# Mixture-of-experts step: the last round's rows kept on chip, the sums of the others loaded before it ends, experts picked by rank

### Which function is being tuned?

```python
probs = softmax(ht @ w_router)                         # 640 tokens x 16 experts
sel = probs + b_router
grp_score = top_k(sel.reshape(-1, 4, 4), 2)[0].sum(-1) # the two best of each group of four
best = argmax(grp_score, axis=-1)
_, idx = top_k(where(in_grp, sel, -inf), 2)            # two experts of the best group
w = take_along_axis(probs, idx); w = w / w.sum()
gu = einsum('td,edf->tef', hb, moe_w_gu)               # each token by its two experts
act = silu(g_) * u_ * gate
moe = einsum('tef,efd->td', act, moe_w_down)
x = x + gt2 * moe
y = rmsnorm(x, final_g)
```

### Which lines change?

The rows of round 13 are not added in memory. DVE writes them to `kept_row` on chip. From the slot table comes a one-hot matrix of those 128 slots against the 640 tokens (`kept_of`), and after the round PE multiplies it with the kept rows, which puts them in token order (`total`); DVE adds that to the sums of rounds 0 to 12, which SP loads once row 12 is added and gate_up(12) is done. The end of a tile is shared: DVE scales the lower half, ACT and POOL the upper. Round 12's down product goes ahead of gate_up(13), with products that nobody reads (`repeated`) in the gaps.

The picks come from a rank: in each group of four every score is compared with every other (tables of 128x320); the three short steps that settle the best group stay. The one-hot rows of the main table come in three parts, pairs 0 and 1, 2 to 5, 6 to 9; the chain from `excess` to `over_base` moves behind them. Tables for the fixed rounds are made first, those for overflow later: DVE makes them behind the main ones, PE multiplies them between the first two rounds, and the decisions on overflow stand behind the first round on DVE. The overflow rounds are asked for after the fixed ones, in one block. The down loads of the first pair both wait for the rows.

```diff
@@ all_tiles
-                if i >= ALWAYS:
-                    if_used(eng, over_used(), i, lambda: step(i))
-                else:
-                    step(i)
-            run(0, SINGLES, each)
-            if_used(eng, over_used(), SINGLES, lambda: run(SINGLES, CAP, lambda i, step: step(i)))
+                step(i)
+            run(0, ALWAYS, each)
+            if_used(eng, over_used(), ALWAYS, lambda: run(ALWAYS, SINGLES, each))
+            if_used(eng, over_used(), SINGLES, lambda: run(SINGLES, CAP, each))
@@ post_loads (SP)
+            sp.wait_ge(*at("pe_did", ("gu", ALWAYS - 2)))
             sp.wait_ge(*at("tile_added"))
             for t in range(NT):
-                sp.dma_start(x1[:, t, :], sum_dram[t * P:(t + 1) * P, :])...
+                sp.dma_start(comb_rows[t], sum_dram[t * P:(t + 1) * P, :])...
             for t in range(NT):
                 sp.wait_ge(*at("dve_did", ("out", t)))
+                sp.wait_ge(*at("pool_did", ("out", t)))
@@ pair_loads (SP)
-                    if i == 0 and l == 1:
+                    if i == 0 and l == 0:
                         for r in range(2):
                             sp.wait_ge(*at(f"rows_landed{r}", r))
@@ post_pool
-                if i >= ALWAYS - 1:
+                if i >= ALWAYS - KEPT - 1:
                     pool.wait_ge(*at("row_added", i))
                     pool.sem_inc(*up("tile_added", i))
-            pool.wait_ge(*at("dve_did", "tokens"))
+            pool.wait_ge(*at("dve_did", "main_tokens"))
...
+            for t in range(NT):
+                pool.wait_ge(*at("act_did", ("out_half", t)))
+                g.tensor_tensor(comb_rows[t][:, 512:D], comb_rows[t][:, 512:D], bc_row[:, 512:D], ALU.mult)...
@@ post_act
+            a.activation(rstd[:, 2, 0:1], eps[:, 0:1], ACT.Abs_reciprocal_sqrt)...
             for t in range(NT):
-                act.wait_ge(*at(PICKS[t]))
+                act.wait_ge(*at("dve_did", ("sum", t)))
...
+                a.activation(comb_rows[t][:, 512:D], comb_rows[t][:, 512:D], ACT.Copy, scale=rstd[:, 1, t:t + 1])...
@@ post_dve, picking (first_max is gone)
+            v.memset(prod[:, 0:NEXP], 0.0)...
+            v.tensor_tensor(ties, others, ours, ALU.is_equal)...
...
+            v.tensor_tensor(ties, ties, earlier_wins..., ALU.mult)...
             v.tensor_reduce(gs, pairs, AX.X, ALU.max)...
+            v.tensor_tensor(beats, others, ours, ALU.is_gt)...
+            v.tensor_reduce(rmax, gs, AX.X, ALU.max)...
+            v.tensor_tensor(beats, beats, ties, ALU.add)...
+            v.tensor_tensor(gp, gs, bc(rmax, 4), ALU.is_equal)...
+            v.tensor_reduce(rank..., beats, AX.X, ALU.add)...
...
+            picked(prod[:, NEXP:], 2.0, ALU.is_lt, "picks")
+            for k in range(2):
+                picked(picks[:, k * NT * NEXP:(k + 1) * NT * NEXP], float(k), ALU.is_equal, "pick")
@@ post_dve, places
+            v.tensor_reduce(of_pick, w3, AX.X, ALU.add)...
...
+            tables(0, ALWAYS, round_i, "main")
+            for first, end in IN_ROW_PARTS:
+                rows(in_row, place_i, first, end, "in_row")
...
+            main = slot_tables(ps[5], 0, ALWAYS, "main")
+            tables(ALWAYS, CAP, over_round_i, "over")
+            rows(over_row, over_place_i, 0, 2 * NT, "over_row")
+            slot_rest(ps[5], 0, ALWAYS, *main, "main")
@@ dve_tiles
+                if first == 0:
+                    overflow()
                 for i in range(first, end):
+                    if i == ALWAYS - 2:
+                        call(i, gate_rows)
+                        call(i, down_half)
...
+            def total(t):
+                dve.wait_ge(*at(PICKS[t]))
+                for hf in range(2):
+                    dve.wait_ge(*at("pe_did", ("total", t) if hf else ("total_half", t)))
+                    cs = slice(hf * 512, (hf + 1) * 512)
+                    v.tensor_tensor(comb_rows[t][:, cs], comb_rows[t][:, cs], ps[TOTAL_BANKS[t][hf]][:, :], ALU.add)...
...
+            total(0)
             for t in range(NT):
+                if t + 1 < NT:
+                    total(t + 1)
+                scaled(t)
@@ pe_tiles
                 call(first + 1, turn_h)
+                if first == 0:
+                    pe.wait_ge(*at("dve_did", ("over_row", 0)))
+                    slot_table(ps[7], ALWAYS, CAP, over_row, "over")
                 call(first, turn_act)
                 for i in range(first, end):
+                    if i == ALWAYS - 2:
+                        call(i, down)
                     if i + 1 < end:
                         call(i + 1, gate_up)
                     if i + 2 < end:
                         call(i + 2, turn_h)
+                    if i == ALWAYS - 2:
+                        repeated(8)
                     if i + 1 < end:
                         call(i + 1, turn_act)
-                    call(i, down)
+                    if i == ALWAYS - 2:
+                        repeated(4)
+                    else:
+                        call(i, down)
...
+            repeated(5)
+            pe.wait_ge(*at("dve_did", ("down", CAP - 1)))
+            for t in range(NT):
+                if t == NT - 1:
+                    pe.wait_ge(*at("dve_did", ("sum", 0)))
+                for hf in range(2):
+                    x = T_.matmul(ps[TOTAL_BANKS[t][hf]][:, :], kept_of[j][:, t * P:(t + 1) * P], kept_row[:, j, hf * 512:(hf + 1) * 512], ...)
```

More of the change, by code:

```diff
@@ L1806, in post_dve @@
-            v.tensor_tensor(prod, pick1, pick2, ALU.add).then_inc(*did("picks"))
+            v.tensor_reduce(rmax, gs, AX.X, ALU.max).then_inc(*did("group_max"))
+            after("beats")
+            after("earlier_ties")
+            v.tensor_tensor(beats, beats, ties, ALU.add).then_inc(*did("beaten"))
+            after("group_max")
+            v.tensor_tensor(gp, gs, bc(rmax, 4), ALU.is_equal).then_inc(*did("group_ties"))
+            after("beaten")
+            v.tensor_reduce(rank.rearrange("p (x j) -> p x j", j=4), beats, AX.X, ALU.add).then_inc(*did("rank"))
@@ new lines, in post_dve @@
+            after("of_expert")
+            v.tensor_tensor(w3[:, 0:2], picks.rearrange("p (s e) -> p s e", e=NEXP).unsqueeze(1).to_broadcast([P, 2, 2 * NT, NEXP]),
+                            of_expert.unsqueeze(2).to_broadcast([P, 2, 2 * NT, NEXP]), ALU.mult).then_inc(*did("pick_prod"))
+            after("pick_prod")
+            after("pos_prod")
+            v.tensor_reduce(of_pick, w3, AX.X, ALU.add).then_inc(*did("of_pick"))
+            after("of_pick")
+            at_pos = of_pick[:, 2, :]
@@ new lines, in post_dve @@
+            v.scalar_tensor_tensor(main_code, is_over, float(P * ALWAYS), main_code, ALU.mult, ALU.add).then_inc(*did("main_kept"))
+            after("main_kept")
+            after("in_half")
+            v.scalar_tensor_tensor(code_i, main_code, float(SLOT_BASE[0]), in_half_i, ALU.add, ALU.subtract).then_inc(*did("code"))
+            after("code")
+            v.tensor_scalar(round_i, code_i, 32768 - P, None, ALU.bitwise_and).then_inc(*did("round"))
+            v.tensor_scalar(place_i, code_i, P - 1, None, ALU.bitwise_and).then_inc(*did("place"))
@@ new lines, in post_dve, with tables @@
+            after("round")
+            def tables(first, end, rounds, key):
+                s2 = in_tile[:, :, 0, first:end]
+                v.tensor_tensor(s2, first_slot[:, first:end].unsqueeze(1).to_broadcast([P, 2 * NT, end - first]), bc(rounds, end - first),
+                                ALU.is_equal).then_inc(*did(key + "_in_tile"))
+                after(key + "_in_tile")
+                v.tensor_tensor(in_tile[:, :, 1, first:end], s2, bc(gates, end - first), ALU.mult).then_inc(*did(key + "_gate_in_tile"))
+                after(key + "_gate_in_tile")
+                v.tensor_tensor(s2, s2, bc(tokid1, end - first), ALU.mult).then_inc(*did(key + "_token_in_tile"))
@@ L2048, in post_pe, with slot_table @@
             pe.wait_ge(*at("pool_did", "consts"))
-            T_.matmul(ps[3][:, 0:NT * NEXP], earlier, prod, start=True, stop=True)
-            T_.matmul(ps[3][:, NT * NEXP:2 * NT * NEXP], ones, prod.rearrange("p (t e) -> p e t", t=NT), start=True, stop=True).then_inc(*did("counts"))
-            pe.wait_ge(*at("dve_did", "in_row"))
-            for s in range(2 * NT):
-                x = T_.matmul(ps[5][:, 0:2 * CAP], in_row[:, s * P:(s + 1) * P], in_tile[:, s, :, :].rearrange("p w i -> p (w i)"),
-                              start=(s == 0), stop=(s == 2 * NT - 1))
-            x.then_inc(*did("slot_tokens"))
+            T_.matmul(ps[3][:, 0:NT * NEXP], earlier, prod[:, NEXP:], start=True, stop=True)
+            T_.matmul(ps[3][:, NT * NEXP:(2 * NT + 1) * NEXP], ones, prod.rearrange("p (t e) -> p e t", e=NEXP), start=True, stop=True) \
+                .then_inc(*did("counts"))
+            def slot_table(bank, first, end, rows, key):
+                for s in range(2 * NT):
+                    if key == "main" and s in [p[0] for p in IN_ROW_PARTS]:
```

(8 more changed lines are left out.)

298 lines of the change are left out of this document (168 added, 130 removed).

### What did one profiled run look like?

One profiled execution on the slowest core, in us unless ns is written; L12 is line 12 of the kernel. 1 busy time (PEld: TensorE's weight loads), 2 busy tenths in 40 slices (PEclk: granted clock), 3 DMA queues, 4 the chain that ended last, 5 costly groups with the idle time before them and its releaser, 6 DMA issues. The chain is left out here.

```text
span 857.1 us, 18558 instructions
## 1 busy us (share of the span) xinstructions
PE 738.0 (86%) x7711; PEld 444.9 (52%) x7711; DVE 480.9 (56%) x1073; ACT 260.8 (30%) x557; POOL 50.7 (6%) x89
## 2 busy tenths in 40 slices
PE   4899999999999758969799897999916999999950
PEld 3455555656555547757677785445614433333310
DVE  1420099955469878988989775344472233323322
ACT  2320113134472475655654541112200000000003
POOL 4000000000000000000000000000001112221110
PEclk9999999999999779979989998999955999999995
DMA  9936155052230001000000018621149999999857
GB/s 334 383 85 238 37 192 196 2 212 84 99 132 33 26 2 31 3 4 4 3 9 6 7 63 337 212 99 49 74 152 346 427 311 345 346 378 366 261 141 265
DMA packets 41053, 134.89 MB, mean 157 GB/s; under 512 B 6255, under 2 KB 8822, under 8 KB 36598
## 3 DMA queue, kind: packets, MB, share of 16 engines
q1 hardware_dynamic: 36692, 118.89, 37.1%
q0 software_dynamic: 4032, 14.68, 6.9%
q10 hardware_dynamic: 242, 0.08, 0.0%
HBM read 116.83 MB, written 17.33 MB: 157 GB/s over the span
## 5 line engine op out<-in xcount | busy, mean ns | idle before, releaser
L722 PE MATMUL banks<-arena 128*128 128x512 f32 x304 | 156.8, 598 | 0.0
L2081 PE MATMUL banks<-arena 128*64 128x512 f32 x448 | 100.6, 602 | 2.7 <-DMA arena<-in_moe_w_gu_dram 1.4
L721 PEld LDWEIGHTS banks<-arena 128*128 128x128 f32 x304 | 56.9, 192 | 69.3 <-issue 69.1
L2081 PEld LDWEIGHTS banks<-arena 128*64 128x64 f32 x448 | 33.5, 139 | 66.8 <-issue 64.9
L721 PE MATMUL banks<-arena 128*128 128x128 f32 x304 | 60.6, 281 | 0.0
L1940 DVE TENSOR_TENSOR arena<-arena,banks 128x256 f32<-128x256 f32 x14 | 5.9, 422 | 89.0 <-ACT arena L1659 89.0
L577 DVE SCALAR_TENSOR_TENSOR arena<-arena 128x640 f32<-128x640 f32 x60 | 48.7, 885 | 0.0
L1659 ACT ACTIVATE arena<-banks 128x256 f32<-128x256 f32 x14 | 5.4, 384 | 139.7 <-PE banks L2081 139.7
L722 PEld LDWEIGHTS banks<-arena 128*128 128x128 f32 x304 | 46.7, 194 | 0.0
L1008 DVE TENSOR_TENSOR arena<-arena 128x30 f32<-128x30 f32 (+14 forms) x120 | 39.9, 332 | 4.1
L2000 PE MATMUL banks<-arena,catBC 128*128 128x512 f32 x80 | 37.5, 624 | 4.5 <-issue 4.5
(11 more groups left out here) (373 smaller groups left out, 1406.3 us busy)
## 6 DMA issues: line engine op xcount, KB each, us to landing
arena<-in_moe_w_gu_dram SPq DMA_DIRECT2D x16, 2048.0 KB, 13.2
arena<-in_ada_w_dram SPq DMA_DIRECT2D x11, 2048.0 KB, 11.7
arena<-in_w_in_dram SPq DMA_DIRECT2D x4, 2048.0 KB, 13.6
arena<-in_moe_w_down_dram SPq DMA_DIRECT2D x8, 1024.0 KB, 9.6
arena<-modulations SPq DMA_DIRECT2D x8, 512.0 KB, 8.2
catBC<-in_moe_w_down_dram SPq DMA_DIRECT2D x4, 1024.0 KB, 5.7
rkvT<-in_moe_w_down_dram SPq DMA_DIRECT2D x4, 1024.0 KB, 9.6
sum_rows<-arena SPq DMA_DIRECT2D x5, 512.0 KB, 2.6
```

The lines of the kernel that those rows point to most:

```text
L721: T_.matmul(ctx_[:, 0:P], w, h1T[:, k, 0:P], start=(k == 0), stop=(k == KD - 1))
L722: x = T_.matmul(lat[:, :], w, h1T[:, k, P:T], start=(k == 0), stop=(k == KD - 1))
L2081: x = T_.matmul(ps[2 + s][rows, :], hT[:, s, c, rows], wgu[buffer_of(i, l)][:, c, :], start=(c == 0), stop=(c == KD - 1))
```

### How fast was the old version?

| | us |
|---|---|
| median of three runs | 860.56 (859.57 to 860.69) |
| the profiled execution | 858.79 |
| its span, first to last instruction | 857.1 |
| PE busy | 738.0 (86%) |
| DVE busy | 480.9 (56%) |
| ACT busy | 260.8 (30%) |
| POOL busy | 50.7 (6%) |

### Faster or slower?

Faster: a run takes 0.56% less time than it did.

The changed kernel takes 856.55 us (median of 20 runs, 853.18 to 859.98); the kernel before takes 860.62 beside it (20 runs, 855.39 to 866.76). The ratio is 0.9944, with an interval of 0.9924 to 0.9963: faster, by 4.8 us (3.2 to 6.5). The number given was 851.2, with a range to 856.5. So the sign was right, the time stands at the upper edge of the range (0.05 us above it; the ratio times the 860.56 that the prediction started from gives 855.7), and about half of the 9.4 us that were forecast came.

What follows compares the result with a forecast made beforehand. PE was taken to bound the fourteen rounds, with DVE's small instructions ahead and chained row additions behind. Start -4.7 and tail -4.7 gave -9.4, so 851.2 us from 860.56; range 847.5 to 856.5.

Steps and rivals of the forecast that it cites:

- Picking and tables: DVE's routing ahead of the rounds: ranked experts 2.5 us sooner, first row fetch leaving at 642.1 instead of 648.78.
- Fetch: First row fetch beside the gate-up weight loads: 0.3 us lost (bounds nothing and 5.2); first turn 6.4 us sooner.
- Overflow table: On PE between second turn and first activation turn: 2.3 us, net +1.7 (bounds 1.5 and 3.8).
- second rival: PE's clock falls after the overflow table; next gate-up takes 9.04 for 7.09, total 853.2 us; chance 0.10.
- The start: Routing, fetch and overflow table up to the first rounds: -6.4 + 1.7 = -4.7 us.
- The last rounds and the row additions: Down(12) ahead of gate-up(13), row add 12 done at 830.55, SP loading the sums at 831.5.
- The jump: PE and DVE passing long unused code at the end: between nothing and 2 us, 0.5 taken, 0.2 showing.
- third rival: Skips at the end cost 3 us instead of 0.5, on-chip rows wait for branches; 853.5 to 854 us; chance 0.08.
- the forecast's own unknowns: Spread given to the 851.2 us sum without any rival: 848.5 to 853.5 us.
- The pace: Output tiles at the end: 2.15 us a tile for DVE and ACT, Pool's product of 512 elements taken as 1.0.
- First rival: Pool's product delays DVE's half scale 1.2 us in each of three tiles; tail 3 us longer, 854.2 us; chance 0.22.

Runs made afterwards that it cites:

- x_no_overflow: Changed kernel with the ten overflow rounds' code left out, so no jump; 852.65 us, ratio 0.9892 to the kernel before.
- x_warm: Changed kernel with one jump for both overflow blocks, overflow table right behind the main one, unread products in PE's waits; 854.26 us, ratio 0.9929.
- x_psum_scale: x_no_overflow with final_g's lower half in PSUM, as second operand of DVE's half scale; 850.41 us (one run).
- x_all: x_warm without unread products behind the overflow table, and with final_g's lower half in PSUM; 852.67 us, ratio 0.9917 to the kernel before.

### Why was the forecast right, and where it failed?

**Picking and tables**: right. The ranked experts come 2.66 us sooner behind R for 2.5, the fetch leaves 6.69 sooner for 6.7. The table of 28 columns took 4.47, as a price by the instruction had it.

**Fetch**: the loss beside the weights was taken as 0.3 and was 0.9 (5.56 from issue to turn for 4.66). It was given back by the first gate-up, 8.56 for 9.04, which was no term of the sum. **Overflow table**: 2.31 for 2.3, at full clock, and the second gate-up at 7.09, so the second rival fell. The start is 4.77 against 4.7, the same to 0.1, by luck: the first turn came 5.79 sooner for 6.4, against which stand the 0.48 of the gate-up and a table that cost 1.50 net for 1.7.

**The last rounds and the row additions**: right. Second gate-ups stand at 667.25 and 667.15, so both traces have one clock here: the sums were asked for at 831.14 against 831.5.

**The jump** is the term that failed. The prediction set 0 to 2 us for PE and DVE, took 0.5, and let 0.2 of it show. PE's pause was 4.15, of which 3.78 is one branch, and the totals behind it took 3.42 for the first tile where 1.76 was set, at the lower clock. So the first square came 3.0 late (839.89 for 836.9), the fifth 2.8 and the end 2.7 (855.1 for 852.4). The two runs with one jump and with none put it there. It is the third rival, which had a chance of 0.08: on-chip rows that wait for branches. The range reached up to the measured time because it took that rival in; the forecast's own unknowns ended at 853.5. The step that misled was the statement that no row shows what such a jump costs PE and DVE. The trace of before has that record: PE's last branch took 3.53 us and DVE's 0.06, while the sum gave DVE's skips 1.2 and the jumps of both together 0.5. It lay there beside the wait for row additions; the change moved it behind its last down product and in front of its totals.

**The pace**: 2.12 for 2.15, with POOL's product 1.27 where 1.0 was taken and 1.26 was the bound; 0.27 at the end. The Trainium skill's figure for it (GPSIMD Engine Reference, 3.1) made an estimated 1.1.

**First rival**: its mechanism exists (1.50 to 1.62 for 0.75), but not in this kernel as it stands. It appears in x_no_overflow, where it eats some 1.6 us, and in x_warm.

**The rest of the miss**, 2.6 us of the 5.4 by which the median lies above 851.2, isn't in the distance from R. The sum was made for executions with the clock that the profile of before had in the mixers. By that rule the changed kernel's execution would take 849.4; the one that had this clock took 852.1, 2.7 above. The medians hold executions of either clock. By how much the two kernels differ in that stayed open: 6.7 us of own part, and 4.1 and 5.2 between the medians of two sets, whose intervals (3.2 to 6.5 and 3.1 to 7.2) reach about that far.

### What carries over to other kernels?

A branch over code that isn't used can take its engine microseconds: here PE's last one took 3.4 to 5.3, in the kernel before too, as a record in the trace that counts as no busy time. When a change takes away the wait that lay over it, put all such code behind one branch that can start under the last work, with no wait for that work in front of it, or behind the last work that counts. Cost a move by what was lying under the wait that it removes. And compare traces by distances from a fixed point behind the unchanged part, where two executions of one kernel agree to 0.1 us while their spans differ by 5.

### What was not expected of the hardware?

- PE's last branch over unused code took 3.4 to 5.3 us (eleven profiles), its earlier ones 0.2 to 0.4 and once 1.3, those of the other engines 0.05 to 0.07. The pauses of PE: 1.4 to 2.2 us with one jump (four kernels), 3.81, 4.15 (twice) and 5.71 with two, 6.37 with three.
- The same 20 us of the mixers, with the same busy shares, ran at a granted clock of 0.82 and 0.67 or of 1.00 in two executions of one kernel; that moved what follows by 4.8 us.
- The first gate-up behind PE's long wait took 8.4 to 10.1 us in kernels with the same code there, and 7.09 in x_warm, where PE had been given work up to the turn ahead of it.
- DVE's product with two operands in SBUF stood behind POOL's when POOL had started 0.2 to 0.35 us ahead, 1.47 to 1.65 us for 0.75 (x_no_overflow and x_warm); with one of them in PSUM it took 0.74 beside POOL's (x_psum_scale, x_all).
